# Hyena's transforms and inverses at other column tiles of the input projection

### What does this kernel compute?

```python
def bidirectional_long_conv(u, h_fwd, h_bwd, skip):
    L = u.shape[1]
    kern = jnp.concatenate([h_fwd, jnp.zeros_like(h_fwd[:1]), h_bwd[:0:-1]], axis=0)
    uf = u.astype(jnp.float32)
    U = jnp.fft.rfft(uf, n=2 * L, axis=1)
    K = jnp.fft.rfft(kern, n=2 * L, axis=0)
    y = jnp.fft.irfft(U * K[None], n=2 * L, axis=1)[:, :L]
    return y + uf * skip.astype(jnp.float32)

def hyena_operator(u, ...):
    uc = short_conv(u, sw, sb)
    v, x1, x2 = jnp.split(uc, 3, axis=-1)
    filt = hyena_filters(L, w1, b1, w2, b2, w3, b3, w4, freq)
    z = x1.astype(jnp.float32) * bidirectional_long_conv(v, filt[:, 0, 0], filt[:, 0, 1], skip[0])
    return x2.astype(jnp.float32) * bidirectional_long_conv(z, filt[:, 1, 0], filt[:, 1, 1], skip[1])
```

### Which lines change?

Of the eight jobs "U" and "I" in the tiles from 12 on, six move to another tile or another place in their tile; ("U", 3, 0) and ("I", 1, 0) stay. The reloads of the filter spectra are issued at other tiles to match. The order of the filters is the same, and the work is the same.

```diff
         MID_JOBS = {5: ("A", 1, 1), 6: ("K", 1, 1), 7: ("K", 0, 0), 8: ("A", 3, 1), 9: ("K", 3, 1),
-                    17: ("I", 0, 0), 19: ("U", 3, 1)}
+                    13: ("U", 1, 0), 17: ("U", 0, 0), 21: ("U", 2, 0)}
         SLOT_JOBS = {4: ("A", 1, 0), 5: ("K", 1, 0), 6: ("A", 0, 0), 7: ("A", 3, 0), 8: ("K", 3, 0), 9: ("A", 2, 0),
-                     10: ("K", 2, 0), 12: ("U", 1, 0), 13: ("U", 1, 1), 15: ("U", 0, 0), 16: ("I", 1, 0),
-                     17: ("U", 3, 0), 20: ("U", 2, 0)}
+                     10: ("K", 2, 0), 14: ("U", 1, 1), 16: ("I", 1, 0), 17: ("U", 3, 0), 18: ("I", 0, 0),
+                     19: ("U", 3, 1)}
...
-                if r in (13, 15, 16, 19):
-                    reload_filter({13: 2, 15: 3, 16: 4, 19: 5}[r])
+                if r in (15, 16, 18, 20):
+                    reload_filter({15: 2, 16: 3, 18: 4, 20: 5}[r])
```

### What did one profiled run look like?

The page is one execution under the profiler, slowest core; times in us unless marked ns, Lnnn a source line. Parts: engine busy times, 40 slices in busy tenths (PEclk is TensorE's granted clock), DMA queues, the critical chain, the costliest instruction groups (busy, mean ns, idle before and its releaser), DMA issues.

```text
span 2104.7 us, 27243 instructions
## 1 busy us (share of the span) xinstructions
PE 2024.6 (96%) x9878; PEld 1642.9 (78%) x9878; DVE 1658.8 (79%) x1347; ACT 1297.2 (62%) x1137; POOL 200.5 (10%) x117
## 2 busy tenths in 40 slices
PE   6999999999779999999999999999999999999996
PEld 5766767678658888888888888888888888888885
DVE  5433857573658888888888888888888888888887
ACT  4213212452257777777777777777777777777775
POOL 1000312110020101010010101011010101101010
PEclk9999999999879999999999999999999999999998
DMA  7225223414479999999999999999999999999994
GB/s 211 93 103 185 71 73 120 168 38 174 182 271 379 360 390 371 390 374 378 386 374 390 373 389 373 379 385 379 386 375 388 373 385 378 379 384 374 390 371 180
DMA packets 311304, 637.60 MB, mean 303 GB/s; under 512 B 20312, under 2 KB 84184, under 8 KB 309722
## 3 DMA queue, kind: packets, MB, share of 16 engines
q1 hardware_dynamic: 307546, 624.01, 81.1%
q0 software_dynamic: 3712, 12.98, 2.6%
HBM read 610.20 MB, written 26.74 MB: 303 GB/s over the span
## 4 chain that ended last, share of the span: by engine, by line
PE 84%; issue 8%; DVE 5%; DMA 1%; ACT 1%; POOL 0%; SPq 0%; POOLq 0%; DVEq 0%; ACTq 0%
PE bank L940 23%; PE bank L942 23%; PE bank L941 23%; PE bank L658 4%; PE bank L739 3%; PE bank L669 2%; PE bank L749 2%; PE bank L979 1%; DVE ysum_sample L1444 1%; PE bank L793 1%; PE bank L717 1%; DMA w_raw<-in_w_in 1%; PE bank L934 1%; DVE uspec L1444 1%; PE bank L768 1%
## 5 line engine op out<-in xcount | busy, mean ns | idle before, releaser
L1714 DVE TENSOR_TENSOR split_ring<-breg,split_ring 128x2048 fp32r<-128x2048 f32 x525 | 1202.0, 2290 | 176.1 <-ACT split_ring L1258 176.1
L1258 ACT CAST split_ring<-breg 128x2048 fp32r<-128x2048 f32 x525 | 1005.7, 1916 | 378.9 <-PE bank L942 378.9
L940 PE MATMUL bank<-split_ring,xe_split 128*128 128x512 f32 (+1 forms) x1536 | 580.7, 378 | 1.6 <-DVE xe_split L1725 1.6
L942 PE MATMUL bank<-split_ring,xe_split 128*128 128x512 f32 (+1 forms) x1536 | 572.2, 373 | 0.0
L941 PE MATMUL bank<-split_ring,xe_split 128*128 128x512 f32 (+1 forms) x1536 | 571.7, 372 | 0.0
L942 PEld LDWEIGHTS bank<-split_ring,xe_split 128*128 128x128 f32 x1536 | 289.8, 189 | 51.4
L940 PEld LDWEIGHTS bank<-split_ring,xe_split 128*128 128x128 f32 x1536 | 290.2, 189 | 49.5 <-DVE xe_split L1725 1.9
L941 PEld LDWEIGHTS bank<-split_ring,xe_split 128*128 128x128 f32 x1536 | 290.3, 189 | 47.8
L940 PE MATMUL bank<-split_ring,ht_split 128*128 128x512 f32 x704 | 275.9, 392 | 2.4 <-DVE ht_split L1733 1.5
L942 PE MATMUL bank<-split_ring,ht_split 128*128 128x512 f32 x704 | 274.6, 390 | 0.0
L941 PE MATMUL bank<-split_ring,ht_split 128*128 128x512 f32 x704 | 274.0, 389 | 0.0
(11 more groups left out here) (225 smaller groups left out, 1662.3 us busy)
## 6 DMA issues: line engine op xcount, KB each, us to landing
breg<-in_w_down SPq DMA_DIRECT2D x176, 1024.0 KB, 7.4
breg<-in_w_up SPq DMA_DIRECT2D x175, 1024.0 KB, 7.8
breg<-in_w_gate SPq DMA_DIRECT2D x174, 1024.0 KB, 7.3
w_raw<-in_w_in SPq DMA_DIRECT2D x24, 512.0 KB, 4.1
filter_spectra<-kf_out SPq DMA_DIRECT2D x6, 1024.0 KB, 5.5
kf<-filter_spectra SPq DMA_DIRECT2D x6, 1024.0 KB, 6.2
w_out_raw<-in_w_out SPq DMA_DIRECT2D x4, 1024.0 KB, 6.8
bias<-in_attn_bias SPq DMA_DIRECT2D x8, 448.0 KB, 5.9
```

Of the source, the lines that this page charges most:

```text
L940: pe.matmul(out, x_hi, w_hi, start=start, stop=False)
L942: return pe.matmul(out, x_lo, w_hi, start=False, stop=stop)
L1258: act.copy(sp_unit[n % SPLIT_RING][0], raw[slot]).then_inc(hi_done, 1)
L1714: dve.tensor_tensor(sp_unit[s][1], raw[later_place(n, e)[0]], sp_unit[s][0].bitcast(F32), ALU.subtract).then_inc(lo_done, 1)
```

### How long did it take before?

| what | value |
|---|---|
| time, median of 3 runs | 2104.87 us (2102.74 to 2105.09) |
| the profiled execution's own time | 2106.48 us |
| its span | 2104.7 us |
| PE busy | 2024.6 us (96%) |
| DVE busy | 1658.8 us (79%) |
| ACT busy | 1297.2 us (62%) |
| POOL busy | 200.5 us (10%) |
| chain that ended last, by engine | PE 84%, issue 8%, DVE 5% |

### Faster or slower?

Run time went up by 0.65%.

The changed kernel took 2119.05 us (2113.81 to 2119.77), the kernel before 2104.86 us in the same series: a ratio of 1.0065, 95% interval 1.0049 to 1.0081. It is slower by 14.2 us.

The account below looks back on a forecast made before the run. The prediction took TensorE to set the pace, so only its waits could change: 19.5 us of new waits against 8.6 us removed give 11 us slower, 2116 us, range 2109 to 2122.

Parts of the forecast that it names:

- the turn of tile 14: Turn of the columns at tile 14: TensorE should wait about 7 us for taps behind a spectral product on VectorE.
- new waits of 19.5 us: Column tiles 12 to 23: TensorE's new waits were to total 19.5 us against 8.6 us removed.
- the old wait of 1.5 us for ScalarE's rows: Before the first sample transform: this 1.5 us TensorE wait should vanish, as the transform stands half a tile later.
- the 2.3 us for a weight split: TensorE's 2.3 us wait for a weight split should vanish, as the last prompt transform no longer sits ahead of it.
- TensorE waits about 8 us at tile 22: Tile 22: about 8 us of waiting behind the prompt transform now mid tile 21, with VectorE also starting late.
- the prompt inverse: Tile 18: the inverse is read only after a whole sample product, so the transform at 19 waits some 2.5 us.
- the sum is 11 us: Whole kernel: new waits of 19.5 us against 8.6 us removed were to make it 11 us slower, 2116 us.
- nothing later has slack: After the changed tiles: no later part of the kernel was expected to take up the 11 us delay.

### Why was the prediction right in its total, and what it had wrong?

The main cause, as measured: the change moves work out of a stretch where VectorE idles into stretches where TensorE stands behind it. Each transform is followed by a 14.6 us product with the filter on VectorE, which takes its work in program order, and the convolution taps and inverse reads that TensorE needs next stand behind it. TensorE's waits in the changed tiles grew from 8.6 to 19.3 us. With the weight split and the taps put ahead of the product on VectorE in tiles 13 and 21, and nothing else touched, the kernel took 2108.3 us against 2103.9 before: most of the loss of 13 to 14 us is VectorE's order. With the first prompt transform and its inverse alone put back to tiles 15 and 17, it took 2110.1 us where the changed kernel took 2118.1: 8.0 of 13.2 us lie in these two jobs.

- That VectorE's order would make TensorE wait at the turn of tile 14, about 7 us: right, 7.09 us in the trace (the turn is the transpose of the columns behind the next tile's projections). But its price is not 7 us. With the first two sample transforms alone moved, the wait is there and the kernel is 3.7 us slower, since the old waits of 1.5 and 3.3 us go. The prediction set these off against each other in its sum, so the sum held.
- That new waits of 19.5 us would replace 8.6: right, 19.3 us in the trace. All of it lies in three turns (16.1 us), the transform at tile 19 (2.3 us) and the one at tile 17 (0.9 us).
- That the old wait of 1.5 us for ScalarE's rows would go because the first sample transform stands later: right; with that transform left in its old place and all later jobs moved, the 1.5 us were there again. That the 2.3 us for a weight split would go because the second prompt transform no longer stands ahead of it: the wait went, but not for this reason. With that transform put back there, the wait did not return. It went because VectorE now does this split (of tile 21) ahead of the product of the transform at tile 19, at 318.83 us, and did it behind that product before, at 332.28 us.
- That TensorE waits about 8 us at tile 22 behind the prompt transform now in the middle of tile 21: wrong as to that transform, so that the size, 7.45 us measured, came out in part by luck. With it put back to tile 20 the turn still waited 7.39 us, because VectorE's order is the same either way. That VectorE starts late there was right: it has two products and two pairs of taps to do after the transform at tile 19. In three kernels a part of the moves was taken back and the turn still waited 7.39 to 7.45 us; the one move that all three keep is that of the sample transform in tile 19 from the middle to the end. With that transform in the middle the turn waited 1.4 to 1.5 us.
- That the prompt inverse is read only after a whole sample product, and so holds the next transform for some 2.5 us: right, 2.3 us. This was named as a small term, and it belongs to the largest part: together with its transform that inverse makes 8.0 of the 13.2 us. All jobs from tile 15 on, moved alone, cost 11.4 us.
- That the sum is 11 us, so 2116: right for the waits, and too small by 2 to 3 us for the time; two series gave 14.2 and 13.2. TensorE idled 80.1 us before, and 91.2 and 91.4 us in two traces of the changed kernel. What the sum put at nothing is that the same matmuls do not always take the same time: TensorE was busy 2020.8 us in one of these traces and 2024.7 in the other, which is nearly all of the 4.1 us between their spans. The waits are the same to a tenth of a microsecond, and yet the sample's second inverse starts at 374.15 us in one and at 376.77 in the other, against 364.21 before. How much of the missing 2 to 3 us is this is not shown: the traced execution of the kernel before lay 1.6 us above its median, and none at the median was traced.

The two places of the split of tile 21 (timeline of VectorE, before, then after; before, it shares its row with the split of tile 22):

```profile
332.28 2.35 DVE L1389 TENSOR_TENSOR w_in_split<-w_raw,w_in_split 128x1024 fp32r<-128x1024 f32 x2
```

```profile
318.83 1.22 DVE L1389 TENSOR_TENSOR w_in_split<-w_raw,w_in_split 128x1024 fp32r<-128x1024 f32 x1
```

How far the waits of TensorE up to the sample's second inverse account for the time, each against the kernel before:

| kernel | waits, us | time, us |
|---|---|---|
| first two sample transforms moved alone | +2.2 | +3.7 |
| all moves, VectorE's taps ahead of the product in tiles 13 and 21 | +4.5 | +4.5 |
| all moves but the first prompt transform and its inverse | +5.9 | +5.3 |
| all moves from tile 15 on alone | +6.8 | +11.4 |
| all moves but the second prompt transform | +10.6 | +10.2 |
| all moves | +10.7 | +14.2 and +13.2 |

Three rows fit within 0.6 us; in the others 1.5 to 4.6 us of the time stand in no wait.

The clock shows in windows of the two traces of the changed kernel, over the transform at tile 19 and over the turn at tile 22 with what follows (window, length, busy time and instructions of TensorE, its weight loads, VectorE, ScalarE and GpSimd, granted TensorE clock, DMA share, GB/s). First the quicker execution, 2113.81 us:

```profile
318.00:331.00 13.00, 12.03 (x39) 7.31 (x40) 5.69 (x9) 1.07 (x2) 1.01 (x1) 1.00 0.43 150
362.00:375.00 13.00, 12.23 (x62) 10.55 (x63) 2.76 (x3) 3.84 (x8) 0.00 (x0) 0.84 0.38 115
```

Then the second trace, with a span of 2116.1 us:

```profile
318.00:331.00 13.00, 11.87 (x32) 6.59 (x33) 4.24 (x7) 1.21 (x3) 0.00 (x0) 0.87 0.43 151
364.00:377.00 13.00, 12.63 (x61) 11.06 (x62) 2.36 (x3) 3.22 (x7) 0.00 (x0) 0.77 0.31 98
```

After the same wait of 2.3 to 2.4 us at tile 19 the clock stayed at full in one execution and spent part of the window at the lower level in the other; the transform took 7.13 us in the one and 8.59 in the other. The Trainium skill, "TensorE: Matmul & The Clock Gate", section "What's actually happening", says that TensorE's clock is gated by how busy it has been of late; these windows agree, with 0.84 and 0.77 behind a wait of 7.45 us, and show that the loss differs between executions of one kernel.

That nothing later has slack to take the delay up was right in the main: of the 9.9 us by which the sample's second inverse starts later, 7.3 are left at the end of the first trace, and of 12.6 in the second 11.4. No later wait took up the rest; matmuls at a higher clock did. The prompt's second inverse took 5.40 us before, at a granted clock of 0.69, and 3.70 in both traces after, at 1.00; the first matmuls of the output projection took 7.34 us at 0.77 and then 5.74 at 1.00.

Still open: whether the place of the second prompt transform is worth something up to 3 us, and what makes up the time in the table that stands in no wait, 1.5 us of it for the first two sample transforms. The trace with these two moved alone has the sample's second inverse only 0.5 us later than before (364.67 against 364.21 us), but its turn at tile 12, ahead of both, had come 1.6 us earlier (200.49 against 202.13), so the stretch between took 2.1 us more, as its waits say.

### What carries over to other kernels?

When a job on one engine leaves a long piece of work on another, place it where that other engine idles, and count which small steps will stand behind it in that engine's order: here two taps of about 1 us each, behind a product of 14.6 us, held TensorE for 7 us. The place of a job on the busy engine alone was no guide: the second prompt transform put back by half a tile left the turn's wait at 7.39 us. Price a change by the net sum of the busy engine's waits, not by the length of one, and allow some microseconds for the clock: executions of the changed kernel took 2113.8 to 2119.8 us.

### What did the runs show of the hardware?

What a wait costs beyond its length varies from one execution to the next of the same kernel: waits alike, the second trace of the changed kernel is 2.6 us further behind at the second inverse and 4.3 us at the first expert matmul (602.6 against 606.9 us).

A product of 14.6 us is long in part because GpSimd works beside it, about 4 us of it by an estimate from these rows (GpSimd has four operations in a product, and beside each one of VectorE's takes 1.1 us more): VectorE's additions and multiplications of 128x512 float32 that overlap GpSimd's take about 1.77 us, those without it 0.69 us (timeline of VectorE, changed kernel):

```profile
224.33 1.78 DVE L1444 TENSOR_TENSOR ysum_sample<-uspec,kf 128x512 f32<-128x512 f32 x1
226.14 0.69 DVE L1444 TENSOR_TENSOR uspec<-uspec,kf 128x512 f32<-128x512 f32 x1
```

GpSimd, same kernel, just before:

```profile
222.19 1.68 POOL L1833 TENSOR_TENSOR uspec<-uspec,kf 128x512 f32<-128x512 f32 x1 [0.63 <-DVE ysum_sample L1461]
223.94 1.62 POOL L1835 TENSOR_TENSOR uspec<-uspec 128x512 f32<-128x512 f32 x1
```

GpSimd is done at 225.56 us, and from then on VectorE runs at 0.69 us an operation. The Trainium skill, "SBUF — State Buffer", section "Who interferes with whom", says that a VectorE instruction with two SBUF inputs contends with a GpSimd instruction that reads SBUF; the 1.77 against 0.69 us agree with it.
